# A mixture-of-experts layer: gate/up in one pass over the weights, and each down product behind the next expert's gate/up

### What is the reference?

```python
def expert_block(args):
    xb, e = args
    gu = xb @ w_gate_up[e] + b_gate_up[e]
    gate = jnp.minimum(gu[:, 0::2], SWIGLU_LIMIT)
    up = jnp.clip(gu[:, 1::2], -SWIGLU_LIMIT, SWIGLU_LIMIT)
    act = gate * jax.nn.sigmoid(SWIGLU_ALPHA * gate) * (up + 1.0)
    return act @ w_down[e] + b_down[e]

ys = lax.map(expert_block, (xs, block_e)).reshape(n_pad, d)
out = jax.ops.segment_sum(ys * row_w[:, None], row_tok, num_segments=t + 1)
```

### Which lines change?

- `gate_up` goes through the four gate/up pieces once. For each 128 rows of them it multiplies the quads by all four column quarters and then the pair group by all four. A piece is free after that.
- The down product of expert i-1 is issued behind gate/up of expert i, and interleaved with the transposes of expert i's activation and of the rows of expert i+1.
- The order of the pieces in the ring follows: gate/up of s, then down of s-1.
- VectorE reads all of the pair group's banks first, then computes the activation of both halves, then that of the quads.
- The transposed activation has two buffers, the row indices, gates and expert selectors have six in place of four, and GpSimd's order of gathers and scatters follows.

Cut to its core (removed `item`, the changes of ScalarE and GpSimd, and the branch for experts with over 128 rows are left out):

```diff
+        STREAM = [(0, j) for j in range(4)]
+        for s in range(1, NE + 1):
+            if s < NE:
+                STREAM += [(s, j) for j in range(4)]
+            STREAM += [(s - 1, j) for j in (4, 5)]
+        place_of = {piece: n for n, piece in enumerate(STREAM)}
...
             for n in range(SLOTS, NE * PARTS):
-                i, j = (n - SLOTS) // PARTS, (n - SLOTS) % PARTS
+                i, j = STREAM[n - SLOTS]
                 if j < 4:
                     sp.wait_ge(gu_free, 4 * i + j + 1)
                 else:
                     sp.wait_ge(down_free, 2 * i + j - 3)
-                if n == FIXED * PARTS:
+                at, part_at = STREAM[n]
+                if at < FIXED:
+                    load(n)
+                    continue
+                if (at, part_at) == (FIXED, 0):
                     sp.wait_ge(order_ready, 1)
-                if n >= FIXED * PARTS and n % PARTS == 0:
-                    e = sp.value_load(item_e[0:1, n // PARTS:n // PARTS + 1], min_val=0, max_val=NE - 1)
-                load(n, e if n >= FIXED * PARTS else None)
+                if part_at in (0, 4):
+                    e = sp.value_load(item_e[0:1, at:at + 1], min_val=0, max_val=NE - 1)
+                load(n, e)
...
+            def pair_read(i):
+                dve.wait_ge(gu_free, i * 4 + 4)
+                for p in range(2):
+                    pairs = sc_bank[p][:, :].rearrange("p (n r) -> p n r", r=2)
+                    nc.vector.tensor_scalar(g_tile[p], pairs[:, :, 0], LIMIT, None, ALU.min).then_inc(g_ready, 1)
+                    nc.vector.tensor_scalar(u_tile[p], pairs[:, :, 1], LIMIT, -LIMIT, ALU.min, ALU.max).then_inc(gu_used, 1)
+            def pair_act(i):
+                for p in range(2):
+                    dve.wait_ge(gu_used, i * 2 + (p + 1))
+                    nc.vector.scalar_tensor_tensor(out=u_tile[p], in0=u_tile[p], scalar=1.0, in1=g_tile[p], op0=ALU.add,
+                                                   op1=ALU.mult).then_inc(u_step, 1)
+                for p in range(2):
+                    dve.wait_ge(u_step, i * 2 + (p + 1))
+                    dve.wait_ge(s_ready, i * 2 + (p + 1))
+                    nc.vector.tensor_tensor(act_rows[p], u_tile[p], act_rows[p], ALU.mult).then_inc(rows_ready, 1)
...
-                last.then_inc(y1_ready, 1)
+                last.then_inc(quad_read, 1)
             def pair_y(buf):
-                return nc.vector.tensor_scalar(ysb[0:PAIR, 512:D], down_bank[PAIR:2 * PAIR, :], gate[buf][0:PAIR, 0:1], None,
-                                               ALU.mult)
-            for i in range(NE):
-                more = dve.value_load(more_sb[0:1, i:i + 1], min_val=0, max_val=1)
-                pair_act(i, 0)
-                dve.wait_ge(quad_gu_done, i + 1)
-                with dve.If(more):
-                    quad_act(i)
-                with dve.Else():
-                    dve.sem_inc(quad_g, 2)
-                    dve.sem_inc(quad_step, 4)
-                pair_act(i, 1)
-                if i + 2 < NE:
-                    dve.wait_ge(idx_done, i + 4)
-                    nc.vector.tensor_reduce(gate[(i + 2) % 4][:], slot_bank[0:BLK, 3:6], AX.X, ALU.add)
-                    read_idx(idx[(i + 2) % 4], i + 3)
-                if i + 1 < NE:
-                    read_xt(i + 1, (i + 1) % 2)
+                nc.vector.tensor_scalar(ysb[0:PAIR, 512:D], down_bank[PAIR:2 * PAIR, :], gate[buf][0:PAIR, 0:1], None,
+                                        ALU.mult).then_inc(y1_ready, 1)
+            flags = [None] * NE
+            for i in range(NE + 1):
+                if i < NE:
+                    flags[i] = dve.value_load(more_sb[0:1, i:i + 1], min_val=0, max_val=1)
+                    pair_read(i)
+                    if i + 2 < NE:
+                        dve.wait_ge(idx_done, i + 4)
+                        nc.vector.tensor_reduce(gate[(i + 2) % 6][:], slot_bank[0:BLK, 3:6], AX.X, ALU.add)
+                    pair_act(i)
+                    with dve.If(flags[i]):
+                        quad_act(i)
+                    with dve.Else():
+                        dve.sem_inc(quad_g, 2)
+                        dve.sem_inc(quad_step, 4)
+                        dve.sem_inc(quads_ready, 1)
+                    if i + 2 < NE:
+                        read_idx(idx[(i + 2) % 6], i + 3)
+                    if i + 1 < NE:
+                        read_xt(i + 1, (i + 1) % 2)
+                if i > 0:
+                    dve.wait_ge(down_free, 2 * i - 1)
+                    if i > 1:
+                        dve.wait_ge(scattered, (i - 1) * 16)
+                    with dve.If(flags[i - 1]):
+                        quad_y(i - 1, (i - 1) % 6)
+                    with dve.Else():
+                        dve.sem_inc(quad_read, 1)
+                    dve.wait_ge(down_free, 2 * i)
+                    pair_y((i - 1) % 6)
...
+            def gate_up(i, x, quads):
+                for p in range(2):
                     for h in range(2):
                         q = 2 * p + h
-                        last = nc.tensor.matmul(sc_bank[p][h * PAIR:(h + 1) * PAIR, :], x[:, k, 0:PAIR],
-                                                w[:, k % 2, q * 512:(q + 1) * 512], start=False, stop=(k == KD - 1))
-                    if p == 1 and k == 0:
-                        last.then_inc(quad_gu_done, 1)
-                    if p == 1 and k % 2 == 1:
-                        last.then_inc(gu_free, 1)
-                    if k == KD - 1 and p == 0:
-                        last.then_inc(gu_done, 1)
-                return last
-            def await_y(i):
-                if not isinstance(i, int) or i > 0:
-                    pe.wait_ge(y0_ready, i)
-                    pe.wait_ge(y1_ready, i)
-            def quad_gu(i, f, x):
-                if f == 0:
-                    await_y(i)
-                for q in range(4):
-                    nc.tensor.matmul(quad_bank[f][q * QUAD:(q + 1) * QUAD, :], onehot_of(i, QUAD),
-                                     bgu3[:, q * 512:(q + 1) * 512], start=True, stop=False)
+                        nc.tensor.matmul(sc_bank[p][h * PAIR:(h + 1) * PAIR, :], onehot_of(i, PAIR),
+                                         bgu3[:, q * 512:(q + 1) * 512], start=True, stop=False)
+                for f in range(quads):
+                    for q in range(4):
+                        nc.tensor.matmul(quad_bank[f][q * QUAD:(q + 1) * QUAD, :], onehot_of(i, QUAD),
+                                         bgu3[:, q * 512:(q + 1) * 512], start=True, stop=False)
                 for k in range(KD):
                     w = gu_tile(slot_of(i, k // 2))
-                    for q in range(4):
-                        nc.tensor.matmul(quad_bank[f][q * QUAD:(q + 1) * QUAD, :],
-                                         x[:, k, PAIR + f * QUAD:PAIR + (f + 1) * QUAD],
-                                         w[:, k % 2, q * 512:(q + 1) * 512], start=False, stop=(k == KD - 1))
+                    if k % 2 == 0:
+                        await_part(i, k // 2)
+                    for f in range(quads):
+                        for q in range(4):
+                            nc.tensor.matmul(quad_bank[f][q * QUAD:(q + 1) * QUAD, :],
+                                             x[:, k, PAIR + f * QUAD:PAIR + (f + 1) * QUAD],
+                                             w[:, k % 2, q * 512:(q + 1) * 512], start=False, stop=(k == KD - 1))
+                    for p in range(2):
+                        for h in range(2):
+                            q = 2 * p + h
+                            last = nc.tensor.matmul(sc_bank[p][h * PAIR:(h + 1) * PAIR, :], x[:, k, 0:PAIR],
+                                                    w[:, k % 2, q * 512:(q + 1) * 512], start=False, stop=(k == KD - 1))
+                    if k % 2 == 1:
+                        last.then_inc(gu_free, 1)
+            def by_flags(i, none, more):
+                with pe.If(flags[i][0]):
+                    with pe.If(flags[i][1]):
+                        more(2)
+                    with pe.Else():
+                        more(1)
+                with pe.Else():
+                    none()
...
+            def down_first(i):
+                if not isinstance(i, int) or i > 0:
+                    pe.wait_ge(y0_ready, i)
+                    pe.wait_ge(y1_ready, i)
                 down_bias(i)
                 await_part(i, 4)
-                pe.wait_ge(act_ready, i * 2 + 1)
-                pair_down(i, 0, 0)
-                pair_down(i, 0, 1)
-                next_x()
-                pe.wait_ge(rows_ready, i * 2 + 2)
-                when("more", turn_quads)
-                turn_pair(1)
-                pair_down(i, 1, 0)
-                pair_down(i, 1, 1)
-                await_part(i, 5)
                 pe.wait_ge(act_ready, i * 2 + 2)
-                when("more", lambda: quad_down(i, 0))
-                when("most", lambda: quad_down(i, 1))
```

(149 more changed lines are left out.)

123 lines of the change are left out of this document (31 added, 92 removed).

### Where does the old version spend its time?

The page is one execution under the profiler, slowest core; times in us unless marked ns, Lnnn a source line. Parts: engine busy times, 40 slices in busy tenths (PEclk is TensorE's granted clock), DMA queues, the critical chain, the costliest instruction groups (busy, mean ns, idle before and its releaser), DMA issues.

```text
span 1436.2 us, 18998 instructions
## 1 busy us (share of the span) xinstructions
PE 1311.2 (91%) x6926; PEld 517.4 (36%) x6926; DVE 470.3 (33%) x1292; ACT 261.3 (18%) x598; POOL 135.9 (9%) x182
## 2 busy tenths in 40 slices
PE   7999997988799999979898979989898989998983
PEld 4445545555233333323232323333232323232321
DVE  2024446536532332313232322223231323232212
ACT  2034445331010111101010101011010101010102
POOL 1000000045010001000000101010100000010100
PEclk9999998999799999999999999999999999999997
DMA  8131111045799999999999999999999999999993
GB/s 294 58 118 59 59 59 59 1 157 231 262 414 384 400 394 393 407 396 403 396 402 401 395 396 392 406 395 406 401 394 400 391 390 404 402 395 399 394 368 130
DMA packets 57277, 452.67 MB, mean 315 GB/s; under 512 B 10089, under 2 KB 10089, under 8 KB 24145
## 3 DMA queue, kind: packets, MB, share of 16 engines
q1 hardware_dynamic: 47360, 424.88, 73.0%
q0 software_dynamic: 6176, 16.79, 4.9%
q10 hardware_dynamic: 3600, 9.07, 1.7%
HBM read 438.24 MB, written 16.79 MB: 317 GB/s over the span
## 4 chain that ended last, share of the span: by engine, by line
PE 69%; DMA 26%; DVE 2%; ACT 1%; issue 1%; SPq 0%; POOLq 0%; DVEq 0%; ACTq 0%
DMA ring<-in_w_gate_up_dram 24%; PE bank L1464 22%; PE bank L1511 9%; PE bank L1488 8%; PE bank L1264 8%; PE bank L1346 4%; PE bank L1261 4%; PE bank L1526 4%; PE bank L1424 2%; PE bank L1284 1%; PE bank L1321 1%; PE bank L1303 1%; PE bank L1454 1%; PE bank L1494 1%; DMA h_rows<-ring 1%
## 5 line engine op out<-in xcount | busy, mean ns | idle before, releaser
L1464 PE MATMUL bank<-ring,big 128*64 128x512 f32 x2048 | 484.0, 617 | 63.4 <-DMA ring<-in_w_gate_up_dram 60.7
L1464 PEld LDWEIGHTS bank<-ring,big 128*64 128x64 f32 x2048 | 144.8, 140 | 343.2 <-issue 250.8
L1511 PE MATMUL bank<-ring,big 128*64 128x512 f32 x1024 | 235.5, 597 | 0.0
L1124 DVE TENSOR_SCALAR big<-bank 128x256 f32<-128x256 f32 x64 | 27.2, 425 | 366.4 <-PE bank L1464 366.4
L1488 PE MATMUL bank<-ring,big 128*32 128x512 f32 x1024 | 118.7, 618 | 0.0
L1264 PE MATMUL bank<-ring 128*128 128x512 f32 x256 | 112.6, 597 | 0.0
L1511 PEld LDWEIGHTS bank<-ring,big 128*64 128x64 f32 x1024 | 68.7, 136 | 121.0 <-issue 114.2
L704 ACT ACTIVATE big<-big 128x256 f32<-128x256 f32 x64 | 26.7, 417 | 364.0 <-DVE big L1124 364.0
L462 POOL TENSOR_TENSOR pausing<-onesrow 1x1 f32<-1x1 f32 x65 | 12.8, 197 | 845.7 <-PE bank L1424 569.1
L1160 DVE TENSOR_SCALAR big<-bank,gate 64x512 f32<-64x512 f32 x32 | 24.1, 752 | 178.6 <-PE bank L1511 178.3
L712 ACT COPY big<-bank 128x256 f32<-128x256 f32 x64 | 24.2, 377 | 281.7 <-PE bank L1494 281.7
(11 more groups left out here) (198 smaller groups left out, 1081.1 us busy)
## 6 DMA issues: line engine op xcount, KB each, us to landing
ring<-in_w_gate_up_dram SPq DMA_DIRECT2D x128, 2048.0 KB, 27.0
ring<-in_w_down_dram SPq DMA_DIRECT2D x64, 2048.0 KB, 25.5
ring<-in_w_in_dram SPq DMA_DIRECT2D x6, 2048.0 KB, 14.4
ring<-in_w_out_dram SPq DMA_DIRECT2D x2, 2048.0 KB, 8.1
ring<-in_x_dram SPq DMA_DIRECT2D x4, 512.0 KB, 6.0
ring<-negc_rows ACTq DMA_DIRECT2D x1, 2048.0 KB, 7.3
h_rows<-ring ACTq DMA_DIRECT2D x4, 512.0 KB, 4.2
acc_rows<-ring ACTq DMA_DIRECT2D x4, 512.0 KB, 10.5
```

What stands on the lines that cost most here:

```text
L1464: last = nc.tensor.matmul(sc_bank[p][h * PAIR:(h + 1) * PAIR, :], x[:, k, 0:PAIR], w[:, k % 2, q * 512:(q + 1) * 512], start=False, stop=( ...
L1511: last = nc.tensor.matmul(down_bank[half * PAIR:(half + 1) * PAIR, :], actT[:, q // 2, jj, (q % 2) * PAIR:(q % 2 + 1) * PAIR], w[:, q % 2, ...
```

### What were the times without the change?

| | |
|---|---|
| time, median of 3 | 1437.75 us (1437.56 to 1438.67) |
| the profiled execution | 1438.05 us, span 1436.2 us |
| PE (TensorE) busy | 1311.2 us, 91% |
| DVE (VectorE) busy | 470.3 us, 33% |
| ACT (ScalarE) busy | 261.3 us, 18% |
| DMA queue of the weights (q1) | 424.88 MB, 73.0% of 16 engines' span |
| gate/up of the pair group, L1464 | 2048 matmuls, 484.0 us busy; TensorE idle before them 63.4 us, of which 60.7 us ended by a landing weight piece |
| gate/up of the quads, L1488 | 1024 matmuls, 118.7 us busy |
| down of the pair group, L1511 | 1024 matmuls, 235.5 us busy |
| reading one bank half for the activation, L1124 | 64 times, mean 425 ns |

### What was predicted before the run?

The prediction took the expert stage to be bound by the transfer of the weights, with gains only at its ends: 11.7 us at the end and perhaps 1 us at the start, so 1437.75 - 12.7 = 1425 us, range 1414 to 1438 us.

### Did it help?

Slower: a run takes 11.6% more time than it did.

The changed kernel takes 1604.42 us (median; 1600.2 to 1606.19) against 1437.65 us before: a ratio of 1.1158, 95% interval 1.114 to 1.1175. It is 167 us slower, where 12.7 us less had been forecast.

A forecast was written before the change was run, and what follows sets the result against it.

The forecast's parts named there:

- It moves the same bytes and issues the same matmuls, so the middle should take as long as now.: Middle of the expert stage: bound by weight transfers at 397 GB/s, so its time was to stay unchanged.
- the rival: Expert stage: switching and waits cost TensorE 6 us per pair, 15 pairs lose 2 us each, about 1446 us; slower 0.12.
- The DMA engines run dry near 1396.7 us, so 11.7 us are saved at the end.: End of the expert stage: TensorE's tail of 16.7 us after the transfers was to shrink to 5, saving 11.7 us.
- 5 us had been reckoned: End of the expert stage: the last scaling was to come about 5 us behind the last landing, after the previous expert's scatter.
- The gap at the start shrinks by perhaps 1 us.: Start of the expert stage: slots come free earlier, so the 3 us gap in 380 to 390 us shrinks by perhaps 1 us.

### Why was the prediction wrong?

The forecast was 1425 us (1414 to 1438); the kernel took 1604.4 us against 1437.7 before.

**The main cause is the form of the program, which the forecast did not look at.** Gate/up was written three times per expert, behind branches, and TensorE leapt over up to 680 matmuls and weight loads at each expert's start. There it then stood idle for 131.5 us in all, 4 us or 7 us at a time. Each of the 24 gaps of over 1 us behind 440 us ended 0.06 us after a compare-and-branch of TensorE's sequencer that had lasted 5.9 to 7.5 us, where one usually lasts 0.2 us, and a packet of instructions was transferred in each. At each of these gaps the granted clock stood at 1.2 GHz for 3.4 to 10.2 us. With gate/up written once, and the order of matmuls and all waits kept, the kernel took 1448.6 us: 156 of the 167 us are gone, 131.5 of idle time and 55.6 of busy time, less about 28 us in which TensorE waits for weights again. The other way round, when in the kernel before a block that 31 of 32 experts skip was made 272 instructions longer, TensorE's idle time put down to nothing before gate/up's matmuls rose from 4.4 to 79.8 us. That kernel took 1470.1 us in place of 1437, but about 14 us of it are two more passes of the one expert that runs the block, and most gaps only took the place of waits for weights.

**"It moves the same bytes and issues the same matmuls, so the middle should take as long as now."** The step that failed. The bytes and the matmuls were the same (6926), and with one copy the middle did run as before: 400 GB/s from 500 to 1390 us against 399. But the same matmuls do not make the same instruction stream, and the branches were in the diff. The kernel left the bound by transfers: from 500 to 1390 us the DMA share was 0.93, against 1.00 before.

**"Switching banks and waits on VectorE cost TensorE up to 6 us per pair of experts, about 1446 us."** This was the rival, and its terms are real: eight quad and eight pair matmuls take 1.00 + 1.87 us where separate passes took 0.86 + 1.72, which is 2.3 us for an expert with one quad group, and the waits for VectorE came to 19.6 us, 1.3 us for each of 15 pairs. But with one copy TensorE still had time to spare in the middle and waited for weights. (The rival's sum does not come out: 15 pairs at 2 us on top of 1425 us are 1455 us, not 1446.) What remained with one copy and the waits set right, 7 us, has another place: the third expert, the one with two quad groups. Its gate/up took TensorE about as long as before (29.8 against 29.1 us), so it is not the switching. But a weight piece came free only every 7.4 us, where a transfer takes 5.2 us, and three pieces were under way as it began, where the kernel before had five. That these two are the reason is read from the trace; no run tests it.

**"The DMA engines run dry near 1396.7 us, so 11.7 us are saved at the end."** The end was read from the mean share of the 16 engines (0.67 of the last ten microseconds). But a piece is usable only when the slowest of them is done, and between a piece's first and last part lay a median 13.1 us. By the landing records the last piece of the kernel before was complete at 1406.5 us, not at 1396.7. TensorE's long tail ran mostly beside transfers: from the last landing to the last scaling of rows it was 6.9 us (1413.35 - 1406.46), not 16.7. In the changed kernel as it stood nothing was saved: its last piece was complete at 1552.9 us, and 50.5 us followed (1603.4 - 1552.9), where 29.7 us had followed before. With one copy and the waits set right the last piece was complete at 1415.86 us, TensorE was released at 1416.28 us, and the last scaling began 4.1 us after the landing, where 5 us had been reckoned:

```profile
1410.99 3.65 PE L1549 MATMUL bank<-ring,big 128*64 128x512 f32 x16 [0.46 <-DMA ring<-in_w_down_dram]
1416.28 3.65 PE L1549 MATMUL bank<-ring,big 128*64 128x512 f32 x16 [1.64 <-DMA ring<-in_w_down_dram]
...
1419.99 0.68 ACT L741 ACTIVATE big<-bank,gate 64x512 f32<-64x512 f32 x1 [10.08 <-PE bank L1549]
```

From the last landing to the end it took 27.1 us (1443.0 - 1415.9) against 29.7 before (1436.2 - 1406.5): 2.6 us saved where 11.7 had been reckoned. With one copy the mechanism was right, and the term was over four times too large, because the old tail had been mis-sized.

**"The gap at the start shrinks by perhaps 1 us."** With one copy and the right waits that gap closed (DMA share 0.96 from 380 to 390 us against 0.70), but others opened: 0.85 from 400 to 410 us, and 0.69 and 0.80 from 450 to 470 us. The last piece landed 9.4 us later than before, and about 8 us of that were lost between 440 and 500 us. 9.4 - 2.6 = 6.8 us is what this kernel still took longer than the one before (1443.0 against 1436.2 us in the profiles, 1444.6 against 1437.7 by the medians).

A smaller fault of the change, not seen in the diff either: TensorE went on waiting for the gate/up pieces by their old numbers, and so for a piece two places later than the one it needed. Mending that alone gave 4.0 us beside one copy, and changed the kernel with three copies by no more than its scatter (1601.4 against 1604.4).

That the leaps cause the gaps is shown by both directions of the edit. How long a leap must be is not shown: with the quads in passes of their own, and two leaps of 136 instructions as in the kernel before, the gaps came all the same and the kernel took 1483 us. What in the program decides between a branch of 0.2 us and one of 6 us stays open.

### What carries over to other kernels?

When a diff puts variants of a long unrolled block behind branches, count the instructions that each path leaps over, and look for idle time put down to nothing right behind the leap, with an instruction packet and a long compare-and-branch of the sequencer in it; keep one copy, with branches around its small differing parts. In a kernel bound by transfers, first ask when the last landing is, by the landings and not by the mean DMA share, and what the consumer still owes at that moment: only that can be saved. When pieces get a new order, look for every place that numbers them, the waits too; a wait that comes too late shows only as a wait for the wrong tensor.

### What did the runs show of the hardware?

- A leap of TensorE cost 1 to 9 us of idle time where it made a gap. In the changed kernel and in the kernel before with the longer leap, a 16.4 KB instruction packet ended in 51 of the 53 gaps of over 1 us counted, and the restart came a median 1.47 us after it; the packet itself takes about 1 us.
- At the end of 49 of these 53 gaps the sequencer stands in a long compare-and-branch, and TensorE restarts 0.06 us after it. Such a branch lasts 5.6 to 7.8 us, the others a median 0.2 us. It costs TensorE only what its queued work does not cover: a branch of 5.8 us left a gap of 3.1 us where it began 2.7 us before TensorE ran out of work, and 1.8 us where it began 4.0 us before. What fills the branch beside the packet's 1 us was not found.
- The gap ahead of the same code differed along the program. Before experts with quads it was 1.1 to 1.5 us and due to VectorE up to 811 us, and 7.0 to 7.5 us with nothing to wait for from 888 us on, in the same run. So a stretch of the trace without the gap does not clear the leap. The Trainium skill's lines of 256 instructions ("Advanced Engine Details and Errata", "ISA Cache") would let the place of the code in its line matter; no run here tests that.
- With one copy of gate/up, its 18 small branches per expert with quads, and 9 without, left TensorE idle for 2.8 us in all before gate/up's matmuls with nothing to wait for.
- The sixteen parts of a weight piece landed over a median 13.1 us in the kernel before, 18.0 us in the one with one copy, and 2.0 us in the changed kernel, where the transfers were no longer the limit.
